# Hybrid RWKV-7 / mLSTM decoder layer on 8 cores: convolution state loaded by ScalarE's queue, mLSTM gates put ahead of the convolution

## What was changed

1. The convolution state is loaded by ScalarE's queue in the prologue, after the constants, into `Hn` in place of `hTf`; TensorE's transposes read it there. SyncE no longer loads it.
2. `if` and `g4` stand ahead of `cv` and `qk` in the order. The gate weights' cast moves from the end of the fifth group into the third, between blocks 29 and 31, so their piece is piece 5, and the `qk` and `tm` pieces move back by one; the bounds in `sp_pieces` stay. The copy into `vext` becomes a step of its own (`vx`), after `tm` 1.
3. SyncE loads n0 and the first part of C0 at `cs`, ahead of the last `tm` piece, and no longer at `g4`.

```diff
-CASTS = [..., (0, 1, 2), (29, 2, 3), (31, 2, 3)] + [(b, 2, 4) for b in range(13, 21, 2)]
-CASTS += [(b, 2, 5) for b in (33, 35, 21, 23, 25, 27)] + [(NBLK, 1, 5)] + [(b, 2, 6) for b in range(37, 69, 2)]
+CASTS = [..., (0, 1, 2), (29, 2, 3), (NBLK, 1, 3), (31, 2, 3)] + [(b, 2, 4) for b in range(13, 21, 2)]
+CASTS += [(b, 2, 5) for b in (33, 35, 21, 23, 25, 27)] + [(b, 2, 6) for b in range(37, 69, 2)]
...
 def pe_S_cv(k):
-        i = mm(pe, pb[:, c * 48:(c + 1) * 48], k.hTf2[0:48, c * 128:(c + 1) * 128], k.ident[0:48, 0:48])
+        i = mm(pe, pb[:, c * 48:(c + 1) * 48], k.Hn[0:48, 2 * c:2 * c + 2, :].rearrange("p s j -> p (s j)"), k.ident[0:48, 0:48])
...
 def act_prologue(k):
+    act.dma_start(out=k.Hn[0:48, :, :].rearrange("p s j -> p (s j)"), in_=k.conv0).then_inc(*m.dma("cv0"))
...
 def dve_S_g4(k):
-    v.wait_ge(*RA.emptied("TM", 1, 0))
+    v.wait_ge(*V.last)
+    v.memset(k.st8[:, 0, 3:4], 0.0).then_inc(*V.put("gtok", 0))
+
+def dve_S_vx(k):
+    v, V = k.dve, k.V
+    v.wait_ge(*k.RA.emptied("TM", 1, 0))
     v.wait_ge(*V.last)
     cp(v, k.vext[:, :, 0:64], k.TM[:, 1, :].rearrange("p (h i) -> p h i", i=64)).then_inc(*V.put("vext", 0))
-    v.memset(k.st8[:, 0, 3:4], 0.0).then_inc(*V.put("gtok", 0))
...
 def pool_prologue(k):
     g.wait_ge(*m.at("w0", 0))
-    pool_casts(k, 11)
+    pool_casts(k, 12)
     g.wait_ge(*m.at("w2", 2))
-    pool_casts(k, 14)
+    pool_casts(k, 15)
     g.wait_ge(*m.at("w0", 3))
-    pool_casts(k, 17)
+    pool_casts(k, 18)
...
 def sp_S_begin(k):
     sp_pieces(k, 5)
-    sp.wait_ge(*m.at('hT', 0))
-    sp.dma_start(out=k.hTf2[0:48, 0:1024], in_=k.conv0).then_inc(*m.dma('cv0'))
     sp_pieces(k, 7)
...
 def sp_S_g4(k):
     sp.dma_start(out=k.sm_o.rearrange('s h -> h s'), in_=k.mT8[:, 0:16], allow_slow_non_contiguous=True).then_inc(*m.dma('pout'))
+
+def sp_S_n0(k):                                  # called at "cs"
+    sp, m = k.nc.sync, k.m
     sp.wait_ge(*k.RV.filled("cvs", 2))
     sp.wait_ge(*m.at("sso"))
     sp.dma_start(out=k.XY[0:16, 1024:1536], in_=k.n0.rearrange('s h j -> s (h j)')).then_inc(*m.dma('n0'))
...
 def sample_order():
-    order += [("cv",), ("qk",), ("tap", 0), ..., ("cvs", 2), ("cs",), ("tm", 1), ("tm", 2), ("tm", 3), ("if",), ("g4",)]
+    order += [("if",), ("g4",), ("cv",), ("qk",), ("tap", 0), ..., ("cvs", 2), ("cs",), ("tm", 1), ("vx",), ("tm", 2), ("tm", 3)]
```

More of the change, by code:

```diff
@@ L28 @@
 W_COLS += [c + 128 * b for c in (4240, 1664, 3200) for b in range(4)]
-CASTS = [(1, 2, 0), (7, 2, 0), (3, 2, 1), (9, 2, 1), (5, 2, 2), (11, 2, 2), (0, 1, 2), (29, 2, 3), (31, 2, 3)] + [(b, 2, 4) for b in range(13, 21, 2)]
-CASTS += [(b, 2, 5) for b in (33, 35, 21, 23, 25, 27)] + [(NBLK, 1, 5)] + [(b, 2, 6) for b in range(37, 69, 2)]
+CASTS = [(1, 2, 0), (7, 2, 0), (3, 2, 1), (9, 2, 1), (5, 2, 2), (11, 2, 2), (0, 1, 2), (29, 2, 3), (NBLK, 1, 3), (31, 2, 3)] + [(b, 2, 4) for b in range(13, 21, 2)]
+CASTS += [(b, 2, 5) for b in (33, 35, 21, 23, 25, 27)] + [(b, 2, 6) for b in range(37, 69, 2)]
 GATES = ((2, 1), (5, 2), (8, 3), (11, 4), (14, 5), (17, 6), (19, 7), (21, 8), (22, 9))
@@ L1761, in sp_samples @@
             sp_S_g4(k)
+        elif name == "cs":
+            sp_S_n0(k)
         elif name == "r9" and at[1] and at[0] < 3:
@@ L1797, in sample_order @@
     pairs += [("fin", 3), ("mend",), ("rend",), ("tg", 0), ("tg", 1)]
-    order += [("cv",), ("qk",), ("tap", 0), ("tap", 1), ("cvs", 0), ("tap", 2), ("cvs", 1), ("tap", 3), ("cvs", 2), ("cs",), ("tm", 1), ("tm", 2), ("tm", 3), ("if",), ("g4",)]
+    order += [("if",), ("g4",), ("cv",), ("qk",), ("tap", 0), ("tap", 1), ("cvs", 0), ("tap", 2), ("cvs", 1), ("tap", 3), ("cvs", 2), ("cs",), ("tm", 1), ("vx",), ("tm", 2), ("tm", 3)]
     return order + pairs
@@ L3211, in dve_program @@
     dve_head(k)
-    sample = {"gates": dve_S_gates, "sh": dve_S_sh, "shl": dve_S_shl, "sgd": dve_S_sgd, "fin": dve_S_fin, "r1d": dve_S_r1d, "r2d": dve_S_r2d, "r3": dve_S_r3, "r3b": dve_S_r3b, "r4": dve_S_r4, "r5": dve_S_r5, "r6": dve_S_r6, "r7": dve_S_r7, "r8": dve_S_r8, "r11": dve_S_r11, "r12": dve_S_r12, "cv": dve_S_cv, "qk": dve_S_qk, "cvs": dve_S_cvs, "tap": dve_S_tap, "cs": dve_S_cs, "if": dve_S_if, "g4": dve_S_g4, "m1": dve_S_m1, "m2": dve_S_m2, "m3": dve_S_m3, "m4": dve_S_m4, "m5": dve_S_m5, "m6": dve_S_m6, "m7": dve_S_m7, "m8": dve_S_m8}
+    sample = {"gates": dve_S_gates, "sh": dve_S_sh, "shl": dve_S_shl, "sgd": dve_S_sgd, "fin": dve_S_fin, "r1d": dve_S_r1d, "r2d": dve_S_r2d, "r3": dve_S_r3, "r3b": dve_S_r3b, "r4": dve_S_r4, "r5": dve_S_r5, "r6": dve_S_r6, "r7": dve_S_r7, "r8": dve_S_r8, "r11": dve_S_r11, "r12": dve_S_r12, "cv": dve_S_cv, "qk": dve_S_qk, "cvs": dve_S_cvs, "tap": dve_S_tap, "cs": dve_S_cs, "if": dve_S_if, "g4": dve_S_g4, "vx": dve_S_vx, "m1": dve_S_m1, "m2": dve_S_m2, "m3": dve_S_m3, "m4": dve_S_m4, "m5": dve_S_m5, "m6": dve_S_m6, "m7": dve_S_m7, "m8": dve_S_m8}
     for name, *at in k.sorder:
```

## The program it belongs to

```python
h = rmsnorm(x, g_norm) * (1.0 + ada_scale[:, None]) + ada_shift[:, None]
p = h @ w_in
p_shift, z_a, qk_pre, v_b, o_b, i_b, f_b, z_b, gl_a, gl_b = split_cols(p, IN_SIZES)
...                                     # branch A: RWKV-7, states shift0 and S0
buf = jnp.concatenate([conv0.astype(qk_pre.dtype), qk_pre], axis=1)
conv = conv_b + sum(buf[:, j:j + T] * conv_w[j] for j in range(CONV_W))
qk = jax.nn.silu(conv)
q_b, k_b = jnp.split(qk, 2, axis=-1)
logf = jax.nn.log_sigmoid((f_b + b_f).astype(f32))
i_pre = (i_b + b_i).astype(f32)
hb, C_T, n_T, m_T = mlstm_chunkwise(hds(q_b), hds(k_b), hds(v_b), i_pre, logf, C0, n0, m0)
# inside, per chunk: b = cumsum(logf); m_t = max(max(b_t - b_s + i_s), b + m0);
#                    weights exp(D - m_t), exp(b + m0 - m_t), exp(-m_t), decay of C0 and n0
```

## Where the time went without the edit

| | |
|---|---|
| time, median of 3 | 1293.38 us (1289.44 to 1294.27) |
| profiled execution | 1293.53 us, span of its slowest core 1292.5 us (core 0) |
| busy over the span | PE 83%, DVE 71%, ACT 58%, POOL 17% |
| PE busy, tenths, 40 slices of 32.3 us | 7795355885781798899999999999989989998975 |
| DMA busy, tenths, same slices | 8998962898653664356577577477567557647665 |
| windows view, 150 to 160 us and 160 to 170 us | no instruction on PE, DVE, ACT or POOL; DMA share 0.97 and 0.73 |
| SyncE's wait for the last cast of the fifth group (`wgb`) | 25.3 us, once |
| loads of `sb_stg` over the whole run | x34, 512.0 KB, 9.0 us from issue to landing (median) |

### Profiler output for the unedited kernel

One profiled execution on the slowest core, in us unless ns is written; L12 is line 12 of the kernel. 1 busy time (PEld: TensorE's weight loads), 2 busy tenths in 40 slices (PEclk: granted clock), 3 DMA queues, 4 the chain that ended last, 5 costly groups with the idle time before them and its releaser, 6 DMA issues.

```text
span 1292.5 us, 38862 instructions; the slowest of 8 cores (1267.4 to 1292.5 us)
## 1 busy us (share of the span) xinstructions
PE 1073.6 (83%) x16232; PEld 883.5 (68%) x16232; DVE 917.7 (71%) x1949; ACT 744.1 (58%) x1577; POOL 215.4 (17%) x319
## 2 busy tenths in 40 slices
PE   7795355885781798899999999999989989998975
PEld 7795243654540577678778778778878878877855
DVE  0010334553543689989999999999999999989864
ACT  1000102332222888888887887877977978857642
POOL 0001021455400003112112102112102111211200
PEclk9976776675776898899999999999999999998988
DMA  8998962898653664356577577477567557647665
GB/s 226 218 227 153 122 186 37 100 134 143 165 163 126 202 192 146 116 166 213 157 252 237 148 241 227 146 255 222 163 220 245 179 168 260 193 131 235 175 195 173
DMA packets 134699, 234.50 MB, mean 181 GB/s; under 512 B 42954, under 2 KB 44235, under 8 KB 133964
## 3 DMA queue, kind: packets, MB, share of 16 engines
q1 hardware_dynamic: 130624, 210.68, 53.0%
q0 software_dynamic: 1152, 18.12, 11.5%
q10 hardware_dynamic: 2748, 3.21, 1.0%
HBM read 236.37 MB, written 31.85 MB: 208 GB/s over the span
## 4 chain that ended last, share of the span: by engine, by line
PE 52%; DMA 16%; ACT 12%; DVE 12%; issue 5%; SPq 3%; POOL 1%; DVEq 0%; ACTq 0%; POOLq 0%
PE pv L171 35%; PE pa L171 16%; DMA sb_stg<-wblk 3%; DMA sb_wr<-wblk 3%; DMA sb_HsR<-S 3%; DMA sb_hTf<-conv 2%; DMA sb_wf<-w_ada 2%; ACT L157 1%; ACT sb_junk L157 1%; DMA wblk<-wblk_in 1%; SPq L1699 1%; DMA sb_Hs_in<-C 1%; ACT sb_NN L157 1%; ACT sb_pv L157 1%; ACT sb_Wp L157 1%
## 5 line engine op out<-in xcount | busy, mean ns | idle before, releaser
L171 PE MATMUL pv<-sb_hTp,sb_wr 128*128 128x256 bf16 x1984 | 239.6, 276 | 8.3 <-ACT sb_acc L157 3.5
L171 PEld LDWEIGHTS pv<-sb_hTp,sb_wr 128*128 128x128 bf16 x1984 | 192.0, 99 | 41.3 <-issue 6.8
L171 PE MATMUL pa<-sb_hTp,sb_wr 128*128 128x256 bf16 x1152 | 139.6, 276 | 5.0 <-ACT sb_Wp L157 1.4
L171 PEld LDWEIGHTS pa<-sb_hTp,sb_wr 128*128 128x128 bf16 x1152 | 109.9, 99 | 24.4 <-ACT sb_NN L157 2.5
L142 DVE SCALAR_TENSOR_TENSOR sb_acc<-sb_QKr,sb_pconv,sb_acc 128x256 f32<-128x256 f32 x192 | 104.7, 611 | 0.0
L171 PE MATMUL pv<-sb_sT,sb_wf 128*128 128x17 f32 x384 | 79.4, 366 | 7.7 <-DMA sb_wf<-w_ada 7.2
L171 PEld LDWEIGHTS pv<-sb_sT,sb_wf 128*128 128x128 f32 x384 | 79.2, 322 | 8.0 <-DMA sb_wf<-w_ada 7.4
L157 ACT ACT_TABLE_LOAD x60 | 77.0, 1283 | 2.5 <-PEq L3261 1.1
L157 ACT ACTIVATE sb_NN<-pa 128x512 bf16<-128x512 f32 (+1 forms) x110 | 58.6, 547 | 3.5 <-PE pa L171 3.5
L136 POOL TENSOR_TENSOR sb_Hm<-sb_Ht,sb_pLt 128x260 f32<-128x260 f32 x32 | 25.3, 791 | 209.1 <-DVE sb_Hp L136 209.1
L171 PE MATMUL pv<-sb_wr,sb_mg 128*128 128x256 bf16 x512 | 58.3, 273 | 1.6 <-DVE sb_mg L136 1.6
(11 more groups left out here) (567 smaller groups left out, 2833.1 us busy)
## 6 DMA issues: line engine op xcount, KB each, us to landing
sb_wr<-wblk SPq DMA_DIRECT2D x272, 512.0 KB, 4.7
wblk<-wblk_in POOLq DMA_DIRECT2D x34, 512.0 KB, 14.5
sb_stg<-wblk SPq DMA_DIRECT2D x34, 512.0 KB, 9.0
sb_wf<-w_ada SPq DMA_DIRECT2D x24, 512.0 KB, 9.7
sb_xh<-xall SPq DMA_DIRECT2D x16, 512.0 KB, 5.6
sb_xp<-xall SPq DMA_DIRECT2D x16, 512.0 KB, 4.4
y<-sb_xp SPq DMA_DIRECT2D x16, 512.0 KB, 3.6
sb_HsR<-S SPq DMA_DIRECT2D x8, 256.0 KB, 8.1
```

Source lines behind the costliest of these rows:

```text
L171: return self.carry(self.h.matmul(out, **kw))
```

## Expected

From 144 to 171 us samples wait for DMA while casts fill the rings. First pair 3, C0 3.3 and n0 1 make 7.3 us, less about 1 for the prologue: 6 us gained, 1287 us, range 1280 to 1295.

## Measured

Change in run time: -0.42%.

The changed kernel takes 1287.49 us (median of 20 runs, 1281.55 to 1295.77) against 1293.26 us before (20 runs): ratio 0.9958, 95% interval 0.9942 to 0.9973, or 5.4 us. The chip has a second, slower state (one of the 20 runs before took 1373.87 us in it), and every ratio here leaves runs in it out and is taken against the kernel before in the same series. Microseconds given with a ratio are worked out from it and 1293. The profiled execution took 1283.8 us; the slowest core of its page is core 3 (1282.8 us), that of the page before was core 0. Cores of one execution differ by some 10 us at these places, so single cores show the order of events here, and sizes come from averages over the eight cores.

The account below looks back on a forecast made before the run.

Parts of the forecast that it names:

- The early state takes 5 us from the end of qk: At the qk projection: without the state's transposes and with the second weight piece sooner, qk ends near 175, not 180 us.
- The gates' 10 us move into the idle stretch, but the last token-major piece is late and takes most of them: Behind the convolution: 10 us move, but the piece is issued near 191 us; the first pair starts 3 us earlier.
- The sum for the piece: Last token-major load: C0 and piece, 1.5 MB at some 170 GB/s, land near 202 us; product ends near 206.
- C0 and n0 are then there, 3.3 + 1.0 us: At C0's products: TensorE no longer waits 3.27 us for C0, and n0 is there too, 1.0 us.
- 192 KB more in the prologue cost 1 us: In the prologue: 192 KB more go through its full queues, taking about 1 us off the gain.
- The slower case: At the last token-major piece: C0 takes 13.18 us ahead of it, first pair 8 us late, 1297 us; slower 0.11.
- It is passed on: Behind C0: the head pairs and the prompt follow in order, so the 6 us gain reaches the time.

## Looking back

### Why the prediction was right on the time, and which of its steps failed

The forecast was 1287 us with 6 us gained; measured were 1287.49 us and 5.4 us. The gain was followed from GpSimd's batch of six casts near 120 us to TensorE's first products with the mLSTM state C0, as an average over the eight cores of a profiled execution: that stretch shrank from 94.9 to 89.7 us. The main cause is that C0 and n0 (its normaliser) are now loaded ahead of the first pair of heads and no longer behind the store of the running maximum. TensorE no longer waits for them, which is 2.2 of the 5.2 us. With C0 and n0 alone loaded early in the kernel before, the same 2.2 us went on all cores and the time fell by 2.8 us (ratio 0.9978, 0.9955 to 1.0000); with that store alone moved out of their way, the same again and 2.6 us (0.9980, 0.9956 to 1.0004). Both intervals reach 1, so the wait is shown on every core and its price in the time less firmly. Another 0.9 us is TensorE's clock: five of the eight cores had a granted clock of 0.83 to 0.86 in the stretch ahead of C0's products and did its work in 5.5 to 5.7 us, where the low clock of 0.50 takes 7.0; before, all eight had 0.50. Why it was granted wasn't tried. The other two parts, the early convolution state and the early gates, were worth 5 and 10 us where they stand, and kept 1 each.

- "The early state takes 5 us from the end of qk": this step failed. With the state alone moved, qk ended 5.0 us sooner, to the tenth what was forecast, but in the changed kernel 1.1 (56.2 to 55.1 us after the casts). The gates are done near 161 us now, so the store of their maximum goes out while the qk weights land; two neighbouring cores then carried 17 and 59 GB/s for five microseconds, and a core whose piece hasn't landed waits. With the store moved to a later place qk ended 51.2 us after the casts on average, 49.3 to 52.3 on the eight cores. The prediction hadn't seen that moving the gates moves this store, too.
- "The gates' 10 us move into the idle stretch, but the last token-major piece is late and takes most of them": right. From the end of qk to that product it took 25.1 us instead of 15.3, and gates and exponentials behind it fell from 14.2 to 3.4: 1.0 us is left. With the piece issued ahead of the convolution's stores, n0 and C0, those 25.1 us fell to 16.9 and the time to a ratio of 0.9924, 4.4 us below the changed kernel. The first pair's start was forecast 3 us sooner; it was 1.1 + 1.0 = 2.1 us. The sum for the piece has a slip and an estimate without a row: 1.5 MB at 170 GB/s from 191 us land near 200 and not 202. On core 3 n0, C0 and the piece (1.6 MB) took 9 us from the first issue, about 180 GB/s.
- "C0 and n0 are then there, 3.3 + 1.0 us": this term was mis-sized. The 3.3 us were core 0's wait; over the eight cores the waits for both were 2.2 us, and the 0.9 us of clock were no part of the forecast. The mechanism was another as well. The prediction took the 13.18 us that C0 needed for C0's own. In the changed kernel C0 lands in 3.7 to 4.5 us and n0 in 1.7 to 3.1, because the 4-byte store no longer runs ahead of them.
- "192 KB more in the prologue cost 1 us": not seen. The batch of six casts is issued at 120.9 us before and at 120.6 after, on average.
- The slower case (C0 takes its 13 us again, ahead of the piece) failed for the same reason: on core 3 C0 took 3.8 us and the piece 6.27.
- "It is passed on", because the head pairs and the prompt follow in order: the prompt does (870.0 us before, 870.6 after), the head pairs don't pass it on one for one. TensorE's waits for the states of the later pairs change with every variant. The convolution state alone brought 6.1 us at C0's products, but the waits behind them grew from 5.1 to 6.5 us, and the time fell by 2.3. The last piece first brought 9.0 us at C0 over the changed kernel, the waits grew from 0.5 to 4.2, and the time fell by 4.4. In the changed kernel itself they fell from 5.1 to 0.5, which the prediction had at nothing; its prompt starts 10.5 us sooner after the casts in the profiled pair. Those two executions lie 9.7 us apart and the ratio over all runs gives 5.4, so how much of this belongs to the change stays open, and so does why these waits fell.

That the total fell so near is partly luck: 4 us were lost at qk that weren't forecast and C0 gave 1 us less, while the late piece cost 2.4 us less than forecast (the product ends 28.6 us after qk and not 31) and the prologue nothing.

### What to carry to other kernels

When work is moved into an idle stretch, list everything that its end releases, stores included: a small store can then meet the loads which that stretch was waiting for. When a step is moved ahead, look at what its place in the queue now delays; here one piece issued 16 us earlier was worth 4.4 us by the ratios, nearly as much as the whole change. Follow a gain to the end of the chain, as later waits can take it back. And read a slow load's time together with what stands ahead of it in its queue: a 32 KB load of 9 us isn't slow by itself.

### What the runs showed of the hardware

After a store of 128 scattered 4-byte numbers (0.5 KB) the queues of its core and of its neighbour nearly stood still for some 4 to 7 us: 44 packets in 5 us on core 3 and 161 on core 2, against 753 on core 3 with the store moved. Core 3 fell together with core 2 right after core 2's store, 9 us ahead of the packets of its own. The Trainium skill, DMA: Bandwidth & Descriptors, section Specifications, says that below 512 bytes the DMA engine reads, modifies and writes; the Trainium skill, HBM Reference, section Specifications (TRN2), says that two cores share the bandwidth of one HBM domain. The cost and the pairs seen here fit both; that it is this mechanism wasn't measured.

While the software queue casts, the hardware queue gets turns by packets and not by bytes. Kernel after, core 3, 140 to 160 us:

```profile
DMA packets 256, 2.20 MB, mean 110 GB/s; under 512 B 148, under 2 KB 148, under 8 KB 191
...
q0 software_dynamic: 126, 2.06, 91.0%
q1 hardware_dynamic: 128, 0.11, 2.6%
```

126 packets of the casts carry 2.06 MB and 128 of the loads 0.11 MB, so loads that are issued in this stretch hardly move before the casts end. From 164 to 168 us, with the casts' bytes through, the hardware queue of the same core carried 545 packets and 1.05 MB. By the section Queues, rings and completion order of the same page of the Trainium skill (DMA: Bandwidth & Descriptors), each DMA engine takes turns between its queues packet by packet; these counts agree with it.

The same work of TensorE ahead of C0's products took 5.5 to 5.8 us at a granted clock of 0.79 to 0.86 and 7.0 us at 0.50, on all 48 cores of the six profiles with early gates.
